# Four weight units through two norms, and their squares added on GpSimd

**Profiler page.** How to read it: one execution, slowest core, us unless ns; L and a number is a source line. 1 busy time by engine, 2 the same in 40 slices (tenths; PEclk the granted TensorE clock), 3 DMA queues, 4 the chain that set the end, 5 groups by cost and what they waited for, 6 DMA issues and landing times.

```text
span 1825.7 us, 25122 instructions
## 1 busy us (share of the span) xinstructions
PE 1455.1 (80%) x10456; PEld 985.8 (54%) x10456; DVE 707.2 (39%) x1257; ACT 588.5 (32%) x1011; POOL 35.6 (2%) x40
## 2 busy tenths in 40 slices
PE   6999995556656566656656567999999999999998
PEld 4788831111111111112111113998998999999997
DVE  4566600000000000000000000997996998478764
ACT  6444410000000000000000001677476776565654
POOL 0000200000000000000000000000000000000201
PEclk9999897888787886787887877999999999999999
DMA  9566799999999999999999999657453755555330
GB/s 399 221 249 248 308 396 428 429 429 429 428 430 427 429 429 428 430 427 429 429 428 429 428 429 428 235 184 208 159 182 137 273 204 187 185 174 173 139 139 24
DMA packets 53266, 573.55 MB, mean 314 GB/s; under 512 B 4928, under 2 KB 15424, under 8 KB 16576
## 3 DMA queue, kind: packets, MB, share of 16 engines
q1 hardware_dynamic: 47440, 563.10, 76.0%
q10 hardware_dynamic: 5744, 9.28, 1.5%
HBM read 568.04 MB, written 4.33 MB: 314 GB/s over the span
## 4 chain that ended last, share of the span: by engine, by line
DMA 44%; PE 36%; DVE 15%; ACT 2%; issue 1%; SPq 0%; DVEq 0%; ACTq 0%
PE bank L1645 36%; DMA ring<-in_w_gate 14%; DMA ring<-in_w_up 14%; DMA ring<-in_w_down 14%; DVE ring_rounded L2443 6%; DVE work L930 2%; DVE work L748 1%; DMA ring<-in_dense 1%; DVE work L920 1%; DVE work_rounded L2366 1%; DMA work<-decay_rows 1%; ACT work L2126 1%; DVE work L739 1%; ACT weights_high_rounded L2126 1%; DVE work L938 1%
## 5 line engine op out<-in xcount | busy, mean ns | idle before, releaser
L1645 PE MATMUL bank<-ring,work 128*32 128x512 f32 x3008 | 486.3, 781 | 296.4 <-DMA ring<-in_w_up 123.1
L1645 PEld LDWEIGHTS bank<-ring,work 128*32 128x32 f32 x3008 | 94.1, 127 | 652.5 <-DMA ring<-in_w_up 205.8
L2126 ACT ACTIVATE work<-bank 128x512 f32<-128x512 f32 (+3 forms) x156 | 73.9, 489 | 998.9 <-PE bank L1645 666.7
L2443 DVE TENSOR_TENSOR ring_rounded<-ring,weights_high_rounded 128x1024 fp32r<-128x1024 f32 x208 | 252.7, 1220 | 79.7 <-ACT weights_high_rounded L2126 79.7
L2126 ACT ACTIVATE weights_high_rounded<-ring 128x1024 fp32r<-128x1024 f32 x244 | 254.0, 1051 | 42.7 <-PE bank L1645 41.4
L2711 DVE TENSOR_TENSOR work<-work,bank 128x512 f32<-128x512 f32 x16 | 16.5, 1030 | 588.4 <-PE bank L1645 588.4
L1645 PE MATMUL bank<-h_high_rounded,weights_high_rounded 128*128 128x256 f32 x1264 | 184.9, 285 | 3.2 <-ACT h_high_rounded L2126 1.8
L1645 PE MATMUL bank<-h_high_rounded,ring_rounded 128*128 128x256 f32 x1264 | 174.4, 277 | 0.6 <-DVE ring_rounded L2454 0.6
L1645 PE MATMUL bank<-h_normed_rounded,weights_high_rounded 128*128 128x256 f32 x1264 | 173.7, 278 | 0.0
L1645 PEld LDWEIGHTS bank<-h_high_rounded,weights_high_rounded 128*128 128x128 f32 x1264 | 161.2, 188 | 13.7 <-issue 7.2
L1645 PEld LDWEIGHTS bank<-h_high_rounded,ring_rounded 128*128 128x128 f32 x1264 | 158.3, 188 | 1.0 <-DVE ring_rounded L2454 0.8
(11 more groups left out here) (267 smaller groups left out, 1193.1 us busy)
## 6 DMA issues: line engine op xcount, KB each, us to landing
ring<-in_w_gate SPq DMA_DIRECT2D x63, 2048.0 KB, 16.1
ring<-in_w_down SPq DMA_DIRECT2D x63, 2048.0 KB, 16.1
ring<-in_w_up SPq DMA_DIRECT2D x61, 2048.0 KB, 16.4
ring<-in_dense SPq DMA_DIRECT2D x60, 2048.0 KB, 8.3
ring<-in_w_ada SPq DMA_DIRECT2D x12, 2048.0 KB, 13.4
work<-in_w_up SPq DMA_DIRECT2D x3, 1024.0 KB, 14.5
bias_diagonals<-work SPq DMA_DIRECT2D x2, 1536.0 KB, 15.1
ring<-in_dense SPq DMA_DIRECT2D x2, 1024.0 KB, 18.7
```

The lines of the kernel that those rows point to most:

```text
L1645: return nc.tensor.matmul(o, lhsT, rhs, start=start, stop=stop)
L2126: return nc.scalar.activation(o, i, f, **kw)
L2443: v.tensor_tensor(as_r(w), w, w_high[:, buffer, :], ALU.subtract).then_inc(s.w_low, 1)
```

**Timings so far.**

- profiled execution: 1827.75 us, span 1825.7 us
- median of three runs: 1827.41 us
- TensorE busy: 1455.1 us (80%)
- VectorE busy: 707.2 us (39%)
- ScalarE busy: 588.5 us (32%)
- GpSimd busy: 35.6 us (2%), 40 instructions
- chain that ended last: DMA 44%, PE 36%, DVE 15%, ACT 2%

**Computes.**

```python
def rmsnorm(x, w):
    xf = x.astype(jnp.float32)
    y = xf * lax.rsqrt(jnp.mean(xf * xf, axis=-1, keepdims=True) + RMS_EPS)
    return (y * w.astype(jnp.float32)).astype(x.dtype)

# second block, its end
    x = x + rmsnorm(merged @ w_out[l], mix_post_norm[l])
    h = rmsnorm(x, ffn_pre_norm[l])                                        # norm 7
    up = causal_dwconv(h @ w_ffn_up[l], ffn_conv_w[l], ffn_conv_b[l])
    f_gate, f_val = jnp.split(up, 2, axis=-1)
    f = (jax.nn.gelu(f_gate, approximate=True) * f_val) @ w_ffn_down[l]
    x = x + rmsnorm(f, ffn_post_norm[l])
# third block, even layer
    proj = hn @ w_in                                                       # hn: norm 9 of x
    log_a = jax.nn.log_sigmoid((a_down @ gla_w_up + gla_b_up).astype(jnp.float32)) / GLA_TAU
```

**Patch.**

- Norms 7 and 9 go the other way: GpSimd adds squares 1 to 6 onto square 0, token sums, roots of token columns, row spread into bank 6; `norm_invert` then copies the row into `RS[:, 1, :]` (`KEPT_ROWS`), since 6 is used again.
- `dense_through_norm` takes the place of `dense_together` there: four units go through the norm together. Per tile four high-high, two low-high (units 0 and 1 only) and four high-low matmuls; then the ends of units 0 and 1, the token sums, all low weights of units 2 and 3, and the spread.
- Unit 4 goes to a spare bank (4 in the feed-forward layer, 5 in the even layer) and waits for no scaling.
- ScalarE makes the high halves of units 4 and 5 right after the root of norm 7; VectorE makes the low half of unit 4 before the first tap.
- In the even layer the transposes of the row go (the token roots are there as columns), and the rank-16 products of the gate come after unit 4 in place of before it.
- `dense_together` keeps only norm 5's form, as it was there.

```diff
-ADDED_NORMS = {2: KT - 2, 4: 2, 6: KT - 2, 8: KT - 2, 10: KT - 2, 11: KT - 2}
+ADDED_NORMS = {2: KT - 2, 4: 2, 6: KT - 2, 7: KT - 2, 8: KT - 2, 9: KT - 2, 10: KT - 2, 11: KT - 2}
...
-TOKEN_NORMS = {2: 7, 4: 4, 6: 6, 8: 6, 11: 6}
+TOKEN_NORMS = {2: 7, 4: 4, 6: 6, 7: 6, 8: 6, 9: 6, 11: 6}
+KEPT_ROWS = (7, 9)
+TOGETHER = 4
...
-            dense_together([(d2_block(u), u % UNITS, B[(PU2 + u) % 4], D1_UNITS + u + 1) for u in range(L_UP, L_UP + 2)],
-                           *normed, IN_AT["up"][0], norm=7)
-            for u in range(2, 2 * FT):
-                unit2(L_UP + u, normed)
+            dense_through_norm([(d2_block(u), u % UNITS, B[(PU2 + u) % 4], D1_UNITS + u + 1) for u in range(L_UP, L_UP + TOGETHER)],
+                               2, *normed, IN_AT["up"][0], norm=7, spare=B[5])
+            pe.wait_ge(s.toep_sb, 3)
+            for u in range(TOGETHER, 2 * FT):
+                tensor_dense2(pe, dense_unit, L_UP + u, normed, PU2 + L_UP + u, bank=B[4] if u == TOGETHER else None)
...
             root(7)
+            for u in range(2):
+                unit_done(d2_block(L_UP + u), block_ends(L_UP + u))
+                weight_high(D1_UNITS + L_UP + u + AHEAD2)
...
             for u in range(2 * FT):
                 scaled(u)
                 if u:
+                    if u == 1:
+                        weight_low(L_UP + AHEAD2)
                     tap(u - 1, 1)
-                    weight_low(L_UP + u - 1 + AHEAD2)
+                    if u > 1:
+                        weight_low(L_UP + u - 1 + AHEAD2)
                     tap(u - 1, 2)
...
-            even(2, 3)
-
-            pe.wait_ge(s.norm_inverted, 10)
-            for t in range(TT):
-                last = nc.tensor.transpose(B[5][:, t * P:(t + 1) * P], RS[:, 1, t * P:(t + 1) * P], ident)
-            last.then_inc(s.gl_mm, 1)
+            tensor_dense2(pe, dense_unit, L_EVEN + TOGETHER, normed, pu3(L_EVEN + TOGETHER), bank=B[5])
+
             pe.wait_ge(s.dense_sb, pu3(L_EVEN) + 1)
...
-            even(4, 5, 6, 7, 8, 9, 10)
+            even(5, 6, 7, 8, 9, 10)
...
-            add_squares(6)
-
-            add_squares(8)
-            add_squares(10)
+            for i in (6, 7, 8, 9, 10):
+                add_squares(i)
...
+            def dense_through_norm(units, early, high, low, base, norm, spare):
...
+                for k in range(KT + 1):
+                    if k < KT:
+                        pe.wait_ge(s.act_high, base + k + 1)
+                        for _, _, bank, counts in units:
+                            if k == 0:
+                                pe.wait_ge(s.w_high, counts)
+                            mm(bank[:, 0:SEQ], w_high[:, (counts - 1) % HIGHS, k * P:(k + 1) * P], high[k], k == 0, False)
+                        if k < KT - 1:
+                            for unit in units[:early]:
+                                low_weights(unit, (k,))
+                    if k:
+                        pe.wait_ge(s.act_low, base + k)
+                        for _, _, bank, counts in units:
+                            mm(bank[:, 0:SEQ], w_high[:, (counts - 1) % HIGHS, (k - 1) * P:k * P], low[k - 1], False, False)
+                for unit in units[:early]:
+                    ends(unit, low_weights(unit, (KT - 1,)))
+                added_token_sums(norm)
+                for unit in units[early:]:
+                    ends(unit, low_weights(unit, range(KT)))
+                spread_roots(norm, spare, 0, 0)
...
                 if i in TOKEN_NORMS:
                     dve.wait_ge(s.norm_spread, list(TOKEN_NORMS).index(i) + 1)
+                    if i in KEPT_ROWS:
+                        link(v.tensor_copy(RS[:, i % 2, :], rstd_row(i)))
```

More of the change, by code:

```diff
@@ L427, in unit_ready, with tensor_dense2 @@
                 dve.wait_ge(s.dense_mm, units_through(unit))
-        def tensor_dense2(pe, dense_unit, unit, act, pu, base=None, first=True, last=True, spare=None):
-            if first:
+        def tensor_dense2(pe, dense_unit, unit, act, pu, base=None, first=True, last=True, bank=None):
+            if first and bank is None:
                 pe.wait_ge(s.dense_sb, pu - 3)
-            dense_unit(d2_block(unit), unit % UNITS, B[pu % 4], *act, D1_UNITS + unit + 1, base, first,
-                       last, spare).then_inc(s.ring_used if block_ends(unit) else s.dense_mm, 1)
+            dense_unit(d2_block(unit), unit % UNITS, B[pu % 4] if bank is None else bank, *act, D1_UNITS + unit + 1, base, first,
+                       last).then_inc(s.ring_used if block_ends(unit) else s.dense_mm, 1)
         def conv_unit(u):
@@ L460, in tensor_block2 @@
             dense_together([(d2_block(u), u % UNITS, B[(PU2 + u) % 4], D1_UNITS + u + 1) for u in range(2)],
-                           *normed, IN_AT["in2"][0], norm=5, low_weights_last=True)
+                           *normed, IN_AT["in2"][0], norm=5)
             def in2(*units):
@@ L919, in scaled @@
                 unit_ready(dve, L_UP + u)
-                v.tensor_tensor(SCALED[:, u % 4, :], B[(PU2 + L_UP + u) % 4][:, 0:SEQ], RS[:, 1, :],
+                bank = B[4] if u == TOGETHER else B[(PU2 + L_UP + u) % 4]
+                v.tensor_tensor(SCALED[:, u % 4, :], bank[:, 0:SEQ], RS[:, 1, :],
                                 ALU.mult).then_inc(s.dense_sb, 1)
@@ L1018, in values3 @@
                         s.ring_used if t == TT - 1 else s.dense_mm, 1)
-            dense_together([(d2_block(u), u % UNITS, B[pu3(u) % 4], D1_UNITS + u + 1) for u in range(L_EVEN, L_EVEN + 2)],
-                           *normed, IN_AT["even"][0], norm=9)
+            dense_through_norm([(d2_block(u), u % UNITS, B[pu3(u) % 4], D1_UNITS + u + 1) for u in range(L_EVEN, L_EVEN + TOGETHER)],
+                               2, *normed, IN_AT["even"][0], norm=9, spare=B[5])
             def logits(kind, q_of, k_of, heads):
@@ L1217, in scalar_block3 @@
             even(0, 1, 2)
-            act.wait_ge(s.gl_mm, 1)
-            link(fn(TOKEN_RSTD, B[5][:, 0:SEQ].rearrange("p (t c) -> p t c", t=TT)[:, :, 0], ACT.Copy))
             act.wait_ge(s.gl_in, 1)
@@ L1325, in scaled @@
                 unit_ready(dve, L_EVEN + n)
-                v.tensor_tensor(tiles(n, 1), B[pu3(L_EVEN + n) % 4][:, 0:SEQ], RS[:, 1, :], ALU.mult).then_inc(s.dense_sb, 1)
+                bank = B[5] if n == TOGETHER else B[pu3(L_EVEN + n) % 4]
+                v.tensor_tensor(tiles(n, 1), bank[:, 0:SEQ], RS[:, 1, :], ALU.mult).then_inc(s.dense_sb, 1)
             scaled(0), scaled(1)
@@ L1675, in dense_unit, with dense_together @@
                 return ins
-            def dense_together(units, high, low, base, norm, low_weights_last=False):
+            def dense_together(units, high, low, base, norm):
                 def low_weights(k):
@@ L1692, in dense_together @@
                             mm(bank[:, 0:SEQ], w_high[:, (counts - 1) % HIGHS, at], high[k], k == 0, False)
-                        if not low_weights_last:
-                            low_weights(k)
                     if k:
@@ L1698, in dense_together @@
                             at = slice((k - 1) * P, k * P)
-                            done = k == KT and not low_weights_last
-                            last = mm(bank[:, 0:SEQ], w_high[:, (counts - 1) % HIGHS, at], low[k - 1], False, done)
-                            if done:
-                                last.then_inc(s.ring_used if sub == UNITS - 1 else s.dense_mm, 1)
+                            mm(bank[:, 0:SEQ], w_high[:, (counts - 1) % HIGHS, at], low[k - 1], False, False)
                         column_sum(norm, k - 1)
-                for block_no, sub, bank, counts in units if low_weights_last else ():
+                for block_no, sub, bank, counts in units:
                     pe.wait_ge(s.w_low, counts)
@@ L1708, in dense_together, with low_weights, ends @@
                     last.then_inc(s.ring_used if sub == UNITS - 1 else s.dense_mm, 1)
+            def dense_through_norm(units, early, high, low, base, norm, spare):
+                def low_weights(unit, tiles_of):
+                    block_no, sub, bank, counts = unit
+                    for k in tiles_of:
+                        if k == 0:
+                            pe.wait_ge(s.w_low, counts)
+                        ins = mm(bank[:, 0:SEQ], as_r(weights(block_no, sub, k)), high[k], False, k == KT - 1)
+                    return ins
+                def ends(unit, ins):
+                    ins.then_inc(s.ring_used if unit[1] == UNITS - 1 else s.dense_mm, 1)
+                for k in range(KT + 1):
+                    if k < KT:
+                        pe.wait_ge(s.act_high, base + k + 1)
+                        for _, _, bank, counts in units:
+                            if k == 0:
+                                pe.wait_ge(s.w_high, counts)
[13 more added lines that the diff above has]
+                spread_roots(norm, spare, 0, 0)
```

21 lines of the change are left out of this document (11 added, 10 removed).

**Estimate beforehand.** VectorE was taken to bound norm 7's stretch, TensorE norm 9's, with the gate's chain behind it. Terms 0.35 + 0.8 + 2 x 1.65 gave +4.45 us, from the 1827.41 median to 1831.8 us; range 1826.8 to 1836.6.

**Outcome.** Run time stayed within half a per cent, up by 0.35%.

The changed kernel takes 1.0035 times as long as before, 95% interval 1.0021 to 1.0048, nine executions of each: 6.4 us slower, 3.8 to 8.8 by the interval. (The medians alone, 1837.45 and 1828.38 us, lie 9.1 us apart; single executions of one kernel differ by 8 to 10 us.) The profiled execution took 1835.82 us, its span is 1834.0 us beside 1825.7. The page of the profile says where to look: GpSimd has twelve instructions more, and in the chain that ended last PE rose from 36 to 42% while DVE fell from 15 to 10%.

The account below looks back on a forecast made before the run.

Parts of the forecast that it names:

- GpSimd's collisions: Loops of norms 7 and 9: GpSimd's six adds and VectorE's work delay each other, costing 1.65 us a place; chance 0.48.
- The meetings: Norm loops: four adds meeting VectorE's multiplies 4 to 7 delay it 0.35 us each, 1.4 us; the fifth adds 0.4.
- the sixth add: End of norm loop: shut out by VectorE's weight subtraction, it ends at 1410.85, so token sums begin at 1410.9.
- Rivals A (no cost): Norms 7 and 9: GpSimd's adds slip in beside VectorE at no cost; +1.15 us, 1828.6 us; chance 0.22.
- C (3.9 a place): Norms 7 and 9: GpSimd gets in only where VectorE pauses, sums +3.9 us each; +8.95 us, 1836.4; chance 0.15.
- Spread, sums and copy ahead of the first scaling: Behind norm loop: sums, low weights, spread and copy make the first scaling 1.2 us later, collisions not counted.
- VectorE's chain at norm 7: Norm 7 through the 48 units: later first scaling less 0.85 us of shorter waits, net +0.35 us at 1542.49.
- TensorE's 2.3 us turn into a longer wait before the last split tile: Feed-forward: TensorE's saved 2.3 us only lengthen its wait for VectorE there, from 1.37 to about 3 us.
- the forecast's own sign of being wrong: Feed-forward: the forecast would be wrong if VectorE waited for TensorE anywhere among the 48 units.
- Norm 9: Third layer's start: low halves and gate products come 0.8 us later and that stays, plus 1.65 us of collisions.
- the chain passes through the gate's logarithm and scan: Behind norm 9: gate products 0.8 us later delay logarithm and scan, then unit 7's low half, which TensorE awaits.
- Rival G: Both norms: TensorE's time is what counts, so its savings shorten the kernel; -5.0 us, 1822.4 us; chance 0.10.

Follow-up runs that it names:

- e1_no_adds: Changed kernel without GpSimd's adds at norms 7 and 9, token sums reading squares 0 and 7 only; 1.0024 times the kernel before.
- e8_products_after: Changed kernel plus one unused full-precision product, 2 to 128 columns, ahead of each of six feed-forward units; 1.0008 times the kernel before.
- e6_one_product: Changed kernel plus one unused full-precision product of 128 columns behind the spread of the roots at both norms; 1.0029 times the kernel before.
- e5_norm9_only: Changed kernel with norm 7's place as before the change, so the new form stands at norm 9 alone; 1.0018 times the kernel before.
- e4: Changed kernel with norm 9 and the even layer's start as before, so the new form stands at norm 7 alone; 1.0026 times the kernel before.
- e9: Kernel before the change plus one unused full-precision product of 64 columns ahead of feed-forward unit 8; 1.0019 times the kernel before.
- v1: Changed kernel with the spread of the roots ahead of the low weights of units 2 and 3, both norms; 1.0013 times the kernel before.
- v2: As v1, with the gate's rank-16 products also ahead of the third layer's fifth unit; 1.0002 times the kernel before.
- e3: Kernel before the change plus four unused products of two columns behind norm 7's column sums; 0.9993 times the kernel before.
- v3_four_adds: As v2, but GpSimd adds only squares 1 to 4 at norms 7 and 9 and TensorE sums tiles 5 to 7; 1.0006 times the kernel before.

**Why the prediction came out as it did.**

The direction and the mechanism that it put first, collisions that delay both norms, were right. Of its 4.45 us, 2.0 were for norm 7's place and 2.45 for norm 9's; measured were 5.47 and 1.44 in the profiled executions. So the sum came within 2.5 us of the measured 6.9 with luck: a loss of 3.5 us that it had not seen, at norm 7, and a gain of 0.9 us, at norm 9, come from TensorE's pace and partly cancel.

- **GpSimd's collisions** (1.65 a place): the size was right, 1.58 by norm 9 of e1_no_adds, the way there was not. Two misses met. The meetings were priced too low, 1.8 us of delay on VectorE where 2.49 were measured. And the sums were to wait for the sixth add, shut out until 1410.85; it ended 1.7 us ahead of them, and what held them was TensorE's own loop behind VectorE's late tiles, of whose delay TensorE's spare time swallowed 0.9. The Trainium skill, SBUF — State Buffer, section Who interferes with whom, calls this an exclusive lock on what the two engines share. The trace agrees: 0.76 and 1.01 us under an add of 0.74, 0.42 and 0.48 alone. Rivals A (no cost) and C (3.9 a place) are out.
- **Spread, sums and copy ahead of the first scaling** (1.2): right, 1.15 in e1_no_adds.
- **VectorE's chain at norm 7** (+0.35, +2.0 with the collisions): right where TensorE is fast (e8_products_after, +1.97).
- **"TensorE's 2.3 us turn into a longer wait before the last split tile"**: this is the step that failed. It took TensorE's pair of units as 48 x 0.114 us, the pace read in the kernel before, as if it belonged to the instructions. In the changed kernel it was 5.65 us, above VectorE's 5.38. The wait before the last split tile, which was to grow from 1.37 to about 3 us, is gone, and the forecast's own sign of being wrong came up: VectorE waits for TensorE from unit 44 on. Term by term: TensorE begins unit 4 at 1415.46, +13.94, where two units less had been begun at +9.24: 0.74 ahead. 44 units at 0.108 us more lose 4.75, the 55 matmuls of the down product ahead of that tile 0.25, the wait ahead of unit 4's low half 0.8, and the 1.5 us in which TensorE had stood before the last tiles are eaten up. That makes the last split tile's first matmul 3.5 us late; by the timeline it is 3.3 (1547.19, +145.67, beside +142.36). The 521 matmuls behind it lose 2.35 us. Together 5.7, measured 5.47. The work of the change doesn't ask for this: e8_products_after has all of it and loses 1.96. So of norm 7's 5.47 us, 2.0 are the change's and 3.5 the pace's.
- **The margin between the two engines** was the warning in the rows. The forecast put TensorE's 5.46 us a pair beside VectorE's 5.38 and called VectorE the bound, since it was behind from the start. With 1.5% between them, a step of 4% in either decides which it is.
- **Norm 9** (2.45): the steps on the way are right: unit 7's third part starts 2.46 us later (1641.89, +29.10, beside +26.64), with waits of 0.81, 0.55, 0.35 and 1.77 us on the way, and the chain passes through the gate's logarithm and scan as forecast. That this stays to the end holds where the pace is before's: 2.28 in e8_products_after, which has after's code there, and 2.34 in e6_one_product. In after it was 1.44 and in e5_norm9_only 1.54, and the missing 0.9 us are TensorE's pace once more, at two places. Behind the wait of 1.77 us before unit 7's third part, after and e5 soon go over to the fast pace, e6 and e8 keep the slow one: 0.3 us. The kernel before ran slow there too, from 1623 to 1642. Of after:

```profile
1641.89 1.01 PEld L1649 LDWEIGHTS bank<-h_high_rounded,ring_rounded 128*128 128x128 f32 x8 [1.77 <-DVE ring_rounded L2478]
1642.83 1.00 PEld L1649 LDWEIGHTS bank<-h_high_rounded,weights_high_rounded 128*128 128x128 f32 x8
1643.76 0.98 PEld L1649 LDWEIGHTS bank<-h_normed_rounded,weights_high_rounded 128*128 128x128 f32 x8
```

  The other 0.65 us come much later, from 1733 to 1759 in after: there after and e5 are fast for nearly all of 26 us, and before, e6 and e8 are slow at the same work. The same window in after and in e6_one_product, whose loops of norm 9 began within 0.2 us of each other:

```profile
1746.00:1758.00 12.00, 12.00 (x107) 1.00 0.55 206
...
1746.00:1758.00 12.00, 12.00 (x103) 1.00 0.55 199
```

- **Rival G** (TensorE's time counts) was half right for the wrong reason: TensorE did come to carry the feed-forward, and it brought a loss, not 5 us of gain.

Open: what picks the pace. The runs show that it can change at a stall or an odd product and is kept in between, and that a product of 64 columns gave the slow one in both kernels; why one outcome or the other follows isn't settled. Nor is how often each comes, as every kernel has one profiled execution. At the start of the feed-forward layer the same code gave the same pace: slow in after, e4 and, up to its first product, e8, fast in before, e5 and, up to its product, e9. Elsewhere it did not: behind the last split tile v1 is slow and v2 fast, and at norm 9 after and e8 differ as told.

**What to carry to other kernels.**

Work moved off TensorE pays only where TensorE carries the chain, and a GpSimd add of 0.74 us laid beside a full VectorE held it up by 0.41 us here, of which 0.26 reached the chain. So compare tile paces first, and try whether the late link (here the gate's products) can go ahead of the new work, which won back 2.7 us. When TensorE slows down at full granted clock with no wait, count matmuls per window: a long stretch without stalls kept the pace with which it began, and one cheap odd product could turn it. A difference of 0.3% in such a kernel may be that pace and not the work that was changed; a run with such a product tells them apart.

**What the hardware showed that was not expected.**

**Two paces.** The same stream (a weight load of 128x128 and a matmul of 256 columns, fp32r) runs at 0.1133 or 0.1178 us from start to start, both with a granted clock of 1.00, for up to 980 in a row without one exception. The Trainium skill, TensorE: Matmul & The Clock Gate, section Back-to-back issue gap, gives N / 2.4 + 2.5 ns as the gap of an isolated matmul at the full clock, an estimate of 109 ns for 256 columns, and says that in a stream of loads and matmuls both operations set the spacing. Measured are 113 and 118, and the measurement decides.

**Half clock after short pauses.** Nine of the 14 profiled executions run the first three microseconds or so of norm 7's loop at the 1.2 GHz level, the other five at 2.4 GHz; among the nine are e3, e5 and e9, whose code is the old one up to there, so it is not the change. Ahead of the loop TensorE does small products, with pauses of 0.65 and 0.85 us. The half clock costs 1.4 to 1.6 us where the loop is the old one (its first scaling at +13.35 to +13.52 instead of +11.95), 1.5 us in the new loop without adds (e1_no_adds: first scaling at +14.64, and at +13.10 at norm 9 at the full clock). In the new loop with adds it costs at most 0.15, as it falls into the same time as the delay by the collisions (sums at +10.71, and at the full clock +10.56 in e4_norm7_only and +10.68 in e6_one_product). Windows of e1_no_adds:

```profile
1542.50:1548.00 5.50, 5.50 (x27) 0.50 0.23 42
1398.00:1401.40 3.40, 3.40 (x17) 0.50 0.05 19
```

The first of these follows TensorE's wait for the last split tile. By its weight loads TensorE waited 3.4 us there in e1_no_adds, and the clock was low for 6.8 us. After 2.6 us in v1_spread_first and v2_gate_first it was low for half as long, after 2.7 us in v3_four_adds not at all, nor after 1.6 us in before. A wait that TensorE can afford may cost half its pace behind it: 27 matmuls in 5.5 us, where 48 fit.
